# Where 32 units of the output projection stand among the steps of the last pair of delta-rule heads

## The chip, the cores and the metric

The kernel runs on the eight cores of one Trainium2 chip, and the cores do not talk to each other. Core c computes the 64 rows (tokens) 64c to 64c+63 of the result; each core sees its tokens at the end of a sequence that is padded in front, so all cores run the same program. The metric is the device time of the slowest core in microseconds (us). Engines are named as in the profile: PE (TensorE; PEld is its weight load), DVE (VectorE), ACT (ScalarE), POOL (GpSimd), and SP, whose queue issues the weight loads from HBM.

## The reference

One layer: three groups of heads side by side, a shared output projection, then a feed-forward network. Cut to its frame and to the group that matters here:

```python
u = rms_norm(h, norm_mix[l]); p = u @ w_in[l]                     # D_MODEL 2048, SEQ 512
o_fox = forgetting_attention(fq, fk, fv, log_f)                   # 6 heads of 128
o_gdn = gated_deltanet(gqkv, gz, ga, gb, ...)                     # 6 heads of 128
o_mem = memory_attention(mq, mk, mv)                              # 4 heads of 128
mix = concat([o_fox, o_gdn, o_mem]); h = h + mix @ w_out[l]       # the output projection
gate, up = split(rms_norm(h, norm_ffn[l]) @ w_gate_up[l], 2)      # FF_DIM 5632
h = h + (silu(gate) * up) @ w_down[l]

def chunked_gated_delta_rule(q, k, v, g, beta):                   # chunks of 64 tokens
    lower = where(strict, (kb @ k.T) * decay, 0); a_mat = lower + eye(64)
    sol = triangular_solve(a_mat, [vb, kb * exp(gc)])             # an inverse per chunk
    u, w = split(sol)
    def step(state, inp):                                         # a scan over 8 chunks
        v_new = u_i - w_i @ state
        o = qg_i @ state + at_i @ v_new
        state = state * exp(gl_i) + kd_i.T @ v_new
        return state, o
```

## The kernel before

Everything is FP32. The input projection runs over 16 groups of columns, one per head; while the columns of a group are multiplied, the heads whose columns are complete are refined in small pieces, called visits, that stand between the projection's matmuls. The delta-rule heads are worked in pairs, in 37 visits (GDN_VISITS). The last pair (heads 4 and 5) has no projection left beside it. Its visits, numbered 0 to 36 from here, are interleaved with the output projection instead.

The output projection is cut into 32 units (N_OUT). A unit multiplies the 64 own rows of one head's result (the tile mix) by 128x1024 of w_out: two matmuls of 512 columns (`mm_unit`, line L638; the trace records each as two, so a unit is "x4"). Units 0 to 13 make the first half of the columns for the first fourteen heads, units 14 to 27 the second half, and units 28 to 31 the two heads of the last pair. The function `out_units(v)` says which units stand in visit v: they are issued first in the visit, and then `gdn_side` issues the pair's own matmuls of that visit. PE takes its instructions strictly in this order.

The pair's own work runs through three parts:

- **Preparation, visits 0 to 6.** DVE makes the short convolution (L1526, L1530), PE in visit 3 the products of the keys (L876) and the transposed keys (L879), in visit 5 the transposed values (L887); ACT, DVE and POOL make the decay, the first 2x2 inverse and its transpose (L1505) and the scaled tiles (L1565, L1569).
- **Inverse, visits 7 to 16.** Five levels, each a chain: PE y (L899, 16 matmuls of 64 columns, 32 records), ACT copies it out (L1243), PE xy (L915), DVE subtracts (L1580) and, up to the fourth level, transposes (L1505). Level 1 also has the matmuls of L905, scaled on DVE by L1574.
- **Pass, visits 17 to 34.** It goes from the last chunk back to the first. A step is PE b (L923 for the first, L928 after), ACT copies it (L1258), PE q (L937), DVE updates (L1593, L1595). In visit 18 stand 28 further matmuls (L951), at the end the sum over all chunks (L943) and the root of the squares (L955, L956). DVE then writes the two heads' result to mix (L1611), which ends the chain.

After visit 36 (units 28 to 31) the two halves are added to the residual (L1694), transposed and normalised, and the feed-forward network runs: 264 units by the same function at L638, two units to a block of 1 MB of weights.

Weights come in blocks of 1 MB over one queue of SP, issued in program order (L594), into 22 places of SBUF. A place is loaded again when the units that read it are done, for which SP waits on the count `unit_done`: units 0 and 1 free the place extra0, units 2 and 3 extra1, and so on; units 16 to 31 stand, two by two, in big0 to big7. As SP waits in order, the load that comes after units 28 and 29 (big6) holds up all later loads.

The order is fixed by the numbers in `out_units`. Before, visits 0 to 5 have two units each (PREP_UNITS = 6), and from visit 6 on four units are spread over each seven visits.

Of the kernel before, what the change touches and what calls it, by code (L numbers as in the profile page):

```python
# [89 lines left out]
OUT_UNIT0 = N_GROUPS * UPG  # L90
OUT_VISIT0 = VPG * N_GROUPS
N_OUT = 2 * KD
PREP_UNITS = 6
GDN_VISITS = 37
N_OUT_VISITS = GDN_VISITS


def out_units(v):

    early = N_OUT - 4  # L100
    if v == N_OUT_VISITS - 1:
        return range(early, N_OUT)
    at = lambda i: 2 * i if i <= PREP_UNITS else min(early, 2 * PREP_UNITS + 4 * (i - PREP_UNITS) // 7)
    return range(at(v), at(v + 1))


# [133 lines left out]
def build(nc, x_t, x_end, mem_t, w_proj, w_out, w_gate_up, w_down, const, gate_mats, par, mask, keep, carry, gate_rows, out):  # L240
    ctx = ExitStack()
    with ctx:
# [377 lines left out]
        def _(pe):  # L620
# [370 lines left out]
            for t in range(N_OUT_VISITS):  # L991
                for j in out_units(t):
                    out_unit(j)
                for n, kind, h, v in head_visit(OUT_VISIT0 + t):
                    gdn_side(n, h, v)
# [875 lines left out]
```

## Time and profile before

| what | us |
|---|---|
| median of three runs | 941.98 (941.03 to 942.31) |
| the profiled execution's own time | 934.79 |
| its span, slowest core (core 2) | 933.0 |
| spans of cores 0 to 7 | 932.7, 932.8, 933.0, 928.9, 932.5, 929.8, 932.9, 930.0 |
| PE busy on core 2 | 809.2 (87% of the span) |
| DVE, ACT, POOL busy on core 2 | 328.0, 265.2, 58.5 |

All positions below are microseconds from the start of a core's span. On core 2 the projection's last matmul stands just before 503.3, unit 0 at 503.3, the first level of the inverse at 519.7, the first step of the pass at 545.6, the end of the chain at 572.4, the feed-forward network from 579.0 on. PE's 87% is an average over stages: which wait ends last has to be read stage by stage. In the views, "PEclk" is the granted share of the TensorE clock (1.00 is 2.4 GHz, 0.50 is 1.2 GHz), "DMA share" the mean busy share of the core's 16 DMA engines, and a bracket behind a row tells the idle time of the engine before it and who ended that.

### The profile page before, as it was taken

To read this page: it belongs to the slowest core of one execution; us is meant where nothing else is said; L and a number is where in the kernel's file an instruction comes from. 1 tells how busy PE (TensorE), PEld (TensorE's weight loads), DVE (VectorE), ACT (ScalarE), POOL (GpSimd) and SP (SyncE) were. 2 spreads that over 40 slices of the span, in tenths; PEclk is the share of its full clock that TensorE was granted. 3 is DMA by queue.
4 is the path that set the end of the run, shared out by engine and by line. 5 is a ranking of instruction groups with operands and counts; after the bars stand their busy time and mean duration, and the time that the engine had idled before them with its cause. 6 is when DMAs were issued, how large, how long until landed. Compare 5 with 4: busy or idle time off the path is not lost.

```text
span 933.0 us, 11996 instructions; the slowest of 8 cores (928.9 to 933.0 us)
## 1 busy us (share of the span) xinstructions
PE 809.2 (87%) x5022; PEld 504.2 (54%) x5022; DVE 328.0 (35%) x563; ACT 265.2 (28%) x441; POOL 58.5 (6%) x85
## 2 busy tenths in 40 slices
PE   5988899999999999999999888999976666666666
PEld 4657699888888788776776454333321111111111
DVE  4555877656745555735374412000000000000000
ACT  6655556645634345423333201100000000000000
POOL 2300100000020010101000200000000000000000
PEclk9997999999999999999999869888999999999999
DMA  9933567677633332331329999999999999999997
GB/s 278 303 93 92 147 210 212 209 249 222 222 92 102 113 103 83 113 116 56 124 82 319 340 348 323 334 346 345 332 345 348 344 333 341 348 345 332 342 345 263
DMA packets 41958, 223.76 MB, mean 240 GB/s; under 512 B 5627, under 2 KB 6011, under 8 KB 22833
## 3 DMA queue, kind: packets, MB, share of 16 engines
q1 hardware_dynamic: 38480, 218.65, 70.6%
q10 hardware_dynamic: 3425, 4.36, 1.8%
q8 instruction: 40, 0.66, 0.3%
q14 instruction: 13, 0.11, 0.0%
HBM read 222.42 MB, written 0.56 MB: 239 GB/s over the span
## 4 chain that ended last, share of the span: by engine, by line
PE 59%; DMA 30%; DVE 7%; ACT 2%; issue 1%; SPq 1%; ACTq 0%; DVEq 0%
DMA w_raw<-in_w_down 14%; PE psum L638 13%; PE psum L625 11%; PE psum L627 9%; PE psum L626 9%; DMA w_raw<-in_w_gate_up 6%; DMA big_raw<-in_w_gate_up 4%; DMA out_raw<-in_w_gate_up 4%; DMA w_raw<-in_w_proj 2%; PE psum L915 2%; PE psum L899 2%; PE psum L644 1%; PE psum L643 1%; PE psum L937 1%; DVE w_lo L1387 1%
## 5 line engine op out<-in xcount | busy, mean ns | idle before, releaser
L625 PE MATMUL psum<-x_hl,w_hi 128*128 128x512 f32 x384 | 161.1, 419 | 13.4 <-DVE x_hl L1393 9.5
L626 PE MATMUL psum<-x_hl,w_hi 128*128 128x512 f32 x384 | 152.6, 397 | 0.0
L1061 ACT ACTIVATE w_hi<-w_raw 128x1024 fp32r<-128x1024 f32 (+1 forms) x128 | 117.9, 921 | 100.6 <-PE psum L644 45.9
L1387 DVE TENSOR_TENSOR w_lo<-w_raw,w_hi 128x1024 fp32r<-128x1024 f32 x88 | 107.8, 1226 | 57.6 <-ACT w_hi L1061 57.2
L1706 DVE TENSOR_TENSOR act_prod<-psum,work 128x256 f32<-128x256 f32 x11 | 4.7, 424 | 318.2 <-ACT work L1367 318.2
L625 PEld LDWEIGHTS psum<-x_hl,w_hi 128*128 128x128 f32 x384 | 73.8, 192 | 33.4 <-issue 15.1
L627 PE MATMUL psum<-x_hl,w_lo 128*128 128x512 f32 x224 | 90.1, 402 | 0.0
L1362 ACT ACTIVATE work<-psum,small 128x512 f32<-128x512 f32 x11 | 7.6, 687 | 262.1 <-PE psum L638 262.1
L626 PEld LDWEIGHTS psum<-x_hl,w_hi 128*128 128x128 f32 x384 | 73.9, 192 | 11.7
L638 PE MATMUL psum<-big_raw,work 128*64 128x512 f32 x232 | 57.6, 628 | 22.4 <-DMA big_raw<-in_w_gate_up 22.4
L627 PE MATMUL psum<-x_hl,w_hi 128*128 128x512 f32 x160 | 62.6, 391 | 0.0
L638 PEld LDWEIGHTS psum<-big_raw,work 128*64 128x64 f32 x232 | 15.7, 142 | 63.8 <-DMA big_raw<-in_w_gate_up 35.8
L627 PEld LDWEIGHTS psum<-x_hl,w_lo 128*128 128x128 f32 x224 | 43.4, 194 | 10.0
L638 PE MATMUL psum<-big_raw,act_prod 128*64 128x512 f32 x152 | 37.6, 616 | 12.2 <-DMA big_raw<-in_w_down 12.2
L638 PE MATMUL psum<-tokens,work 128*64 128x512 f32 x136 | 34.2, 636 | 9.0 <-DMA tokens<-in_w_gate_up 9.0
L625 PE MATMUL psum<-um_hi,w_hi 128*128 128x256 f32 x128 | 38.2, 299 | 2.5 <-issue 2.1
L626 PE MATMUL psum<-um_lo,w_hi 128*128 128x256 f32 x128 | 36.1, 282 | 0.0
L627 PE MATMUL psum<-um_hi,w_lo 128*128 128x256 f32 x128 | 36.1, 282 | 0.0
L1387 DVE TENSOR_TENSOR w_hi<-w_raw,w_hi 128x512 fp32r<-128x512 f32 x40 | 28.3, 708 | 20.2 <-ACT w_hi L1061 20.2
L644 PE MATMUL psum<-w_lo,x_own 128*128 128x256 f32 x128 | 33.7, 285 | 0.0
L643 PE MATMUL psum<-w_hi,x_own 128*128 128x256 f32 x128 | 33.6, 284 | 0.0
L627 PEld LDWEIGHTS psum<-x_hl,w_hi 128*128 128x128 f32 x160 | 30.0, 188 | 6.6
(312 smaller groups left out, 1122.2 us busy)
## 6 DMA issues: line engine op xcount, KB each, us to landing
w_raw<-in_w_proj SPq DMA_DIRECT2D x108, 512.0 KB, 4.3
big_raw<-in_w_gate_up SPq DMA_DIRECT2D x29, 1024.0 KB, 33.1
big_raw<-in_w_down SPq DMA_DIRECT2D x19, 1024.0 KB, 32.2
tokens<-in_w_gate_up SPq DMA_DIRECT2D x17, 1024.0 KB, 32.2
split_raw<-in_w_gate_up SPq DMA_DIRECT2D x12, 1024.0 KB, 31.1
extra_raw<-in_w_gate_up SPq DMA_DIRECT2D x10, 1024.0 KB, 32.0
big_raw<-in_w_out SPq DMA_DIRECT2D x8, 1024.0 KB, 14.5
w_raw<-in_w_gate_up SPq DMA_DIRECT2D x8, 1024.0 KB, 32.5
```

What stands on the lines that cost most here:

```text
L625: mm(dst, ahi, bhi, start=first, stop=False)
L626: mm(dst, ahi, blo, start=False, stop=False)
L627: return mm(dst, alo, bhi, start=False, stop=last)
L638: ins = mm(acc[OWN * q:OWN * q + OWN, :], own, raw_unit(u)[:, 512 * q:512 * q + 512], start=first, stop=last)
L643: mm(dst, own, hi, start=first, stop=False)
L644: return mm(dst, own, lo, start=False, stop=last)
L899: last = mm(y_ps[s, 64 * c:64 * c + 64], coup[s, (l - 1) % 2, c], inv[s, 0, c], start=True, stop=True)
L915: last = mm(xy, yb[s, c], part(inv[s, 1, c], l, False), start=True, stop=True)
L937: last = mm(q_ps[a], kbg[s, c], b_sb[s, c], start=True, stop=True)
L1061: fn(split_slots(u)[0], raw_unit(u), ACT.Copy).then_inc(hi_done, 1)
L1362: fn(gu_tok, bank[c % 2], ACT.Copy, scale=r2).then_inc(sem("gu_copied"), 1)
L1387: tt(lo, raw_unit(u), hi.bitcast(F32), ALU.subtract).then_inc(lo_done, 1)
```

## The change

Only the table changes. Visits 0 to 6 now hold 2, 2, 2, 2, 3, 4 and 4 units, 19 in all; from visit 7 on one unit stands in each third visit (9, 12, 15, 18, 21, 24, 27, 30, 33). So 19 units stand ahead of the inverse, where 13 stood (units 0 to 11 in the preparation and unit 12 just ahead of the first level). Three units stand within the inverse instead of five, and six instead of ten from visit 17 on. The last four units stay where they were. No instruction is added or removed on any engine, and the order on DVE, ACT, POOL and SP does not change.

```diff
-PREP_UNITS = 6
+PREP_UNITS = [2, 2, 2, 2, 3, 4, 4]
 def out_units(v):
-    early = N_OUT - 4
+    early, prep, n = N_OUT - 4, sum(PREP_UNITS), len(PREP_UNITS)
     if v == N_OUT_VISITS - 1:
         return range(early, N_OUT)
-    at = lambda i: 2 * i if i <= PREP_UNITS else min(early, 2 * PREP_UNITS + 4 * (i - PREP_UNITS) // 7)
+    at = lambda i: sum(PREP_UNITS[:i]) if i <= n else min(early, prep + (i - n) // 3)
     return range(at(v), at(v + 1))
```

On PE, around the transposed values (L887) and the first level of the inverse (L899, L905, L915); a unit is a row of L638 with x2:

```order
 L638 MATMUL psum<-w_raw,mix 64x512 x4
+L638 MATMUL psum<-own_raw,mix 64x512 x4
+L638 MATMUL psum<-split_raw,mix 64x512 x2
 L887 MATMUL psum<-cst,work 128x128 x8
-L638 MATMUL psum<-own_raw,mix 64x512 x2
+L638 MATMUL psum<-split_raw,mix 64x512 x2
+L638 MATMUL psum<-big_raw,mix 64x512 x6
 L899 MATMUL psum<-work 64x64 x16
 L905 MATMUL psum<-tokens,work 64x64 x2
 L915 MATMUL psum<-work 64x32 x16
-L638 MATMUL psum<-own_raw,mix 64x512 x2
+L638 MATMUL psum<-big_raw,mix 64x512 x2
```

Six more units come ahead of the first level; behind it a unit stands as before.

On PE, levels 2 to 5 of the inverse, before:

```order
L899 MATMUL psum<-work 64x64 x16
L915 MATMUL psum<-work 64x32 x16
L638 MATMUL psum<-split_raw,mix 64x512 x2
L899 MATMUL psum<-work 64x64 x16
L638 MATMUL psum<-split_raw,mix 64x512 x2
L915 MATMUL psum<-work 64x32 x16
L899 MATMUL psum<-work 64x64 x16
L638 MATMUL psum<-big_raw,mix 64x512 x2
L915 MATMUL psum<-work 64x32 x16
L899 MATMUL psum<-work 64x64 x16
L638 MATMUL psum<-big_raw,mix 64x512 x2
L915 MATMUL psum<-work 64x32 x16
```

and the same levels now:

```order
L899 MATMUL psum<-work 64x64 x16
L915 MATMUL psum<-work 64x32 x16
L899 MATMUL psum<-work 64x64 x16
L638 MATMUL psum<-big_raw,mix 64x512 x2
L915 MATMUL psum<-work 64x32 x16
L899 MATMUL psum<-work 64x64 x16
L915 MATMUL psum<-work 64x32 x16
L638 MATMUL psum<-big_raw,mix 64x512 x2
L899 MATMUL psum<-work 64x64 x16
L915 MATMUL psum<-work 64x32 x16
```

The units between y (L899) and xy (L915) of levels 4 and 5 are gone, and of the two that stood ahead of y and xy of level 3 one is left; a unit now stands between levels 4 and 5.

On PE, the steps of the pass behind the 28 matmuls of L951, before:

```order
L951 MATMUL psum<-work 128x64 x14
L638 MATMUL psum<-big_raw,mix 64x512 x2
L928 MATMUL psum<-tokens,work 64x64 x2
L638 MATMUL psum<-big_raw,mix 64x512 x2
L937 MATMUL psum<-work 128x64 x2
L928 MATMUL psum<-tokens,work 64x64 x2
L638 MATMUL psum<-big_raw,mix 64x512 x2
L937 MATMUL psum<-work 128x64 x2
L928 MATMUL psum<-tokens,work 64x64 x2
L638 MATMUL psum<-big_raw,mix 64x512 x2
```

and now:

```order
L951 MATMUL psum<-work 128x64 x14
L928 MATMUL psum<-tokens,work 64x64 x2
L638 MATMUL psum<-big_raw,mix 64x512 x2
L937 MATMUL psum<-work 128x64 x2
L928 MATMUL psum<-tokens,work 64x64 x2
L937 MATMUL psum<-work 128x64 x2
L638 MATMUL psum<-big_raw,mix 64x512 x2
L928 MATMUL psum<-tokens,work 64x64 x2
L937 MATMUL psum<-work 128x64 x2
L928 MATMUL psum<-tokens,work 64x64 x2
```

A step was b (L928), q (L937) and at least one unit; now two units go with three steps, and some steps have none.

## Rows read from the trace of the kernel before

**Rows 1.** Busy time of engines in stretches, core 2: stretch, length, engines, PEclk, DMA, GB/s

```profile
503.00:520.00 17.00, 17.00 (x110) 7.21 (x110) 13.48 (x24) 5.76 (x11) 3.41 (x3) 0.88 1.00 332
...
680.00:920.00 240.00, 157.01 (x660) 42.96 (x656) 2.97 (x7) 7.50 (x14) 0.00 (x0) 1.00 1.00 343
```

**Rows 2.** Span and mean granted clock of the cores, here cores 0 and 2

```profile
core 0: 932.7 us, clock 0.973
...
core 2: 933.0 us, clock 0.965
```

**Rows 3.** Timeline of DVE (start, duration): end of the chain, core 0, then core 2

```profile
562.12 0.35 DVE L1611 TENSOR_TENSOR mix<-psum,tokens 128x64 f32<-128x64 f32 x2
...
572.01 0.36 DVE L1611 TENSOR_TENSOR mix<-psum,tokens 128x64 f32<-128x64 f32 x2
```

**Rows 4.** DMA issue after units 28, 29, us to landing: cores 2, 0, 6

```profile
big_raw<-in_w_down SPq DMA_DIRECT2D x1, 1024.0 KB, 6.7
...
big_raw<-in_w_down SPq DMA_DIRECT2D x1, 1024.0 KB, 14.5
...
big_raw<-in_w_down SPq DMA_DIRECT2D x1, 1024.0 KB, 11.8
```

**Rows 5.** Timeline of PE, preparation: core 2, the last row core 4

```profile
512.95 2.33 PE L638 MATMUL psum<-out_raw,mix 128*64 128x512 f32 x8
...
517.31 1.27 PE L887 MATMUL psum<-cst,work 128*128 128x128 f32 x8
...
519.72 1.30 PE L899 MATMUL psum<-work 64*64 64x64 f32 x32
...
521.34 1.12 PE L915 MATMUL psum<-work 64*64 64x32 f32 x32 [1.08 <-DVE tokens L1574]
```

**Rows 6.** Timeline of PE, inverse and start of the pass, core 2

```profile
524.34 1.15 PE L899 MATMUL psum<-work 64*64 64x64 f32 x32 [0.16 <-DVE work L1505]
526.17 1.12 PE L915 MATMUL psum<-work 64*64 64x32 f32 x32 [0.69 <-ACT work L1243]
...
533.23 1.15 PE L899 MATMUL psum<-work 64*64 64x64 f32 x32 [1.36 <-DVE work L1505]
...
539.33 1.98 PE L899 MATMUL psum<-work 64*64 64x64 f32 x32 [1.36 <-DVE work L1505]
...
545.58 0.48 PE L923 MATMUL psum<-tokens,work 64*64 64x64 f32 x4 [0.52 <-DVE work L1580]
...
551.50 1.97 PE L638 MATMUL psum<-big_raw,mix 128*64 128x512 f32 x4
```

**Rows 7.** Timeline of PE, pass, core 3

```profile
543.43 1.08 PE L638 MATMUL psum<-big_raw,mix 128*64 128x512 f32 x4
544.34 0.28 PE L928 MATMUL psum<-tokens,work 128*64 128x64 f32 x4
...
546.52 0.34 PE L928 MATMUL psum<-tokens,work 128*64 128x64 f32 x4 [0.67 <-DVE tokens L1595]
...
547.65 0.44 PE L937 MATMUL psum<-work 64*128 64x64 f32 x4
548.76 0.34 PE L928 MATMUL psum<-tokens,work 128*64 128x64 f32 x4 [0.67 <-DVE tokens L1595]
...
553.05 0.28 PE L928 MATMUL psum<-tokens,work 128*64 128x64 f32 x4
553.66 0.44 PE L937 MATMUL psum<-work 64*128 64x64 f32 x4 [0.32 <-ACT work L1258]
...
554.94 0.28 PE L928 MATMUL psum<-tokens,work 128*64 128x64 f32 x4
```

**Rows 8.** Busy time in stretches: core 4, core 2 and core 3

```profile
525.00:530.00 5.00, 3.88 (x44) 2.08 (x46) 1.13 (x2) 0.60 (x1) 1.09 (x1) 0.71 1.02 347
...
540.00:545.00 5.00, 5.00 (x61) 3.19 (x58) 0.00 (x0) 0.60 (x1) 0.00 (x0) 0.50 1.01 346
...
550.00:555.00 5.00, 4.35 (x35) 2.24 (x36) 1.42 (x6) 0.45 (x2) 0.00 (x0) 1.00 0.95 341
```

## The prediction

> **What bounds the kernel now.** I read the stretches first. From 503 to 520 us PE of core 2 is busy 17.00 of 17.00 us and the DMA share is 1.00; from 680 to 920 the DMA share is still 1.00, but PE is busy only 157 of 240 us [rows 1]. So the end of the kernel goes at the pace of the weight loads, and PE is late only in the stage that the change touches. The cores confirm it. The pair's chain ends at 562.5 us on core 0 and at 572.4 on core 2 [rows 3], 9.9 us apart, and yet the two cores end 0.3 us apart [rows 2]. A chain that ends later costs nothing as long as the load queue does not run empty.
>
> How much later is that? The load into the place of units 28 and 29 waits for those units, which come right behind the chain, and every later load stands in line behind it. It landed 6.7 us after its issue on core 2, 14.5 on core 0, 11.8 on core 6 [rows 4]. The 6.7 us are what it takes with hardly anything left ahead of it in the queue. So core 2 had no lead left, core 0 had 14.5 - 6.7 = 7.8 us, core 6 5.1 us. I call this the lead. What the chain loses beyond it is lost at the end, one for one, since behind it the loads run at the full DMA rate and cannot catch up [rows 1].
>
> **The change part by part.** No instruction is added or removed; 15 units move ahead of other PE work, and nothing moves on DVE, ACT, POOL or SP.
>
> *Ahead of the inverse.* Six more units (19 instead of 13) stand before the first level. Four units and nothing else lie between 512.95 and 517.31 on core 2, 1.09 us each at the granted clock of this stage; at the full clock a unit takes 0.91 (543.43 to 544.34) [rows 5, 7]. PE is busy throughout [rows 1], and the first level at 519.72 has no idle time in front of it [rows 5]: nothing hides the units. That makes 6 x 1.09 = 6.5 us on cores 0 to 3. On core 4 (as on 6), which is at the full clock here, PE waits 1.08 us for DVE inside level 1 [rows 5]; the longer preparation covers about 1.0 of that: 6 x 0.91 - 1.0 = 4.5 us.
>
> *Within the inverse.* A unit ahead of y lies under the transpose on DVE (PE waits there 1.36 us without one), one between y and xy lies under ACT's copy, for which PE waits 0.69 [rows 6]; there 0.91 to 1.08 us of unit [rows 7] stick out by 0.2 to 0.4. Three stood there, one is left: 2 x 0.3 = 0.6 us gained.
>
> *In the pass.* With a unit between b and q a step takes 2.24 us (546.52 to 548.76), with one ahead of b 1.89 (553.05 to 554.94). Without a unit it takes the two bare halves, 553.05 to 553.66 and 547.65 to 548.76: 0.61 + 1.11 = 1.72 [rows 7]. Before, the six steps were two of 2.24, one with both kinds (2.24 + 0.17), three of 1.89: 12.6. Now two of 2.24, two of 1.89, two of 1.72: 11.7. Gain 0.9 us. The unit dropped behind the 28 matmuls lay under the copies: 0.
>
> *Loads.* Units 12 to 26 end earlier, so their places are loaded earlier; but the queue is full then and already moves at a share of 1.00 [rows 1]: 0. Units 28 and 29 follow the chain.
>
> Sum with the clock as before: 6.5 - 0.6 - 0.9 = 5.0 us later on cores 0 to 3, 3.0 on cores 4 to 7. The loads' lead swallows that on core 0 (7.8) and core 6 (5.1), not on core 2.
>
> *The clock.* It fell from 1.00 (2.4 GHz) to 0.50 (1.2 GHz) on every core during the inverse. Core 4 shows the usual case, a mean of 0.71 from 525 to 530 [rows 8]: a short low stretch, about one level long. On core 2 it stayed at 0.50 from the fourth level into the pass [rows 8]. In each case PE had just done small matmuls with no unit for the better part of a level. In the pass of core 3, where a unit stands in every step, about 2 us apart, it kept 1.00 [rows 8]. After the change the distance from unit to unit is one and a half levels (about 6.5 us at 4.45 a level) in the inverse, and in the pass, by the halves above, 2.7 to 3.1 us at the full clock. These are distances at which the clock fell before, in the inverse surely, in the pass probably; and core 2 shows that small matmuls with single units between them need not bring it back.
>
> What a low clock costs: a level without a unit is y, copy, xy, DVE. At 0.50, y takes 1.98, and I take xy, of as many matmuls, at the same: 1.98 + 0.69 + 1.98 + 1.36 = 6.0 us against 4.45, the mean of the two from 524.34 to 533.23 [rows 6], so 1.6 us each and about 9 for a whole inverse with its three units. For the pass: its start takes 5.92 us at 0.50 (545.58 to 551.50, PE hardly waiting) [rows 6], half of it at 1.00: 2.9. The last sum over the chunks is like the 28 matmuls in that start: estimated 2. Five units at 1.97 instead of 1.08 [rows 6, 7]: 4.5. The b and q matmuls of six steps: estimated 2. Together 11.4 us. Bounds: 0 and 9 + 11.4 = 20.4 us, less what the core paid before, about 1.7 on ordinary cores and 7.4 on core 2 (two levels, the start of the pass, a unit or two).
>
> I take two levels low (3.3) and nine tenths of the pass (10.2), nearer to core 2's stretch than to core 4's since the units are now further apart than on either. That is 13.5 - 1.7 = 11.8 more on an ordinary core. Beyond the lead: core 0 5.0 + 11.8 - 7.8 = 9.0 us, core 6 3.0 + 11.8 - 5.1 = 9.7, core 2 5.0 + 13.5 - 7.4 - 0 = 11.1. The slowest core counts: about 10 us. The profiled execution took 934.79 us with a span of 933.0, the median of the runs is 941.98; I add the difference to the median: **952.0 us**. For the page: chain end near 576 to 581 on most cores, span near 943.
>
> **A rule that speaks against the fall of the clock.** Core 4's clock fell although no idle time of PE in these rows is over 1.4 us [rows 5, 6, 8]. The Trainium skill (TensorE: Matmul & The Clock Gate, HAM oscillation) names as the rule only that long idle gaps between bursts of matmuls must be avoided. By that rule the clock would have stayed at 1.00 here before and would stay there now, and the time would be that of the first rival. The trace disagrees for this stage: the clock fell without such a gap.
>
> **The rivals.** *The lead swallows it (same, 0.21).* The clock does no worse than before, as the dense units ahead of the inverse and a lucky position of the rest let it recover within a level. Then the chain ends 3 to 5 us later, under the lead on all cores but one like core 2: 942.0 us, or 947 where such a core appears, which I count as slower. For it: ordinary cores recovered at once. Against: their next unit was close, and two of five units are gone from the inverse, four of ten from the pass. It decides at a chain end of about 570 us on cores 0, 1, 2, 4 and 6; cores 3, 5 and 7 end 3 us earlier and have as much more.
>
> *The clock is low through nearly everything (inside the forecast).* 5.0 + 20.4 - 1.7 - 7.8 = 15.9 us on core 0: 957.9.
>
> *Faster (0.06).* If in runs without the profiler the queue ran empty already, and the clock with units spread as before was mostly low, then five-odd units that no longer stick out at 0.50 (each 1.97 - 0.69 = 1.3 us) would give 6.5 us back against the 6.5 of the preparation, and the level-1 wait on cores 4 to 7 another 1: at best 940. For it only the 7.2 us between the profiled execution and the median, which no row explains; against it the full queue [rows 1].
>
> That the units do not move is excluded by the order of PE's instructions.
>
> **How the numbers follow.** Slower by over 0.2% (1.9 us, about what a measurement of this kernel can tell from no change): the forecast at 952 with its milder and harsher cases, 944 to 958, 0.73. Within 0.2%: 0.21. Faster: 0.06. The range goes from 942.0, the middle of the second case, to 958: it leaves out 0.10 + 0.06 below and some 0.03 above.
>
> **What would show it.** The first level of the inverse at 526 on core 2, 522 to 523 on the others: right for the preparation. PEclk of 0.50 to 0.8 in the stretches from 530 to 570 on most cores: right for the clock; 1.00 there means the first rival. The load behind units 28 and 29 at 6.5 to 7 us from issue to landing on all the slow cores, and the DMA share below 0.9 for some 10 us around 580: right for the lead. If the chain ends before 570 everywhere and the span is still 943, the bound is not the queue and the reasoning falls; if the chain ends at 578 and the span stays 933, the lead was larger than the landing times told.

## The result, and the profile after

The changed kernel takes **951.21 us** (950.01 to 953.18, four runs), the one before in the same comparison 941.64 (941.03 to 942.31): a ratio of 1.0104, 95% interval 1.0085 to 1.0122, so about 9.6 us slower. The forecast was 952.0. The profiled execution took 953.18 with a span of 951.4 on core 4, 18.4 us above the span of before; why that is more than 9.6 is taken up below. In the last of the four runs two cores took hardly longer than before, 933.3 us (core 3) and 934.8 (core 7), at mean granted clocks of 0.990 and 0.981; the other six took 940.8 to 948.2 at 0.957 to 0.971. So what costs the time is not on every core of every run.

The page, first: PEclk and DMA in 40 slices of the span (23.3 us each before, 23.8 after), the kernel before and then the changed one.

```profile
PEclk9997999999999999999999869888999999999999
...
DMA  9933567677633332331329999999999999999997
...
PEclk9998999999999999999999656999999999999999
...
DMA  9933476677533415232259995999999999999997
```

There are two new things to see: three slices in a row with PEclk at 5 or 6, from 523 to 595 us, where before one slice had 6, and one slice, at 571 to 595, in which the DMA engines are busy only half of the time. After that they are full again to the end, so what was lost there stays lost. Core 2 in the stretches of [rows 1], with four others between (stretch, length, PE, PEld, DVE, ACT, POOL busy, PEclk, DMA share, GB/s):

```profile
503.00:520.00 17.00, 17.00 (x114) 7.22 (x112) 13.41 (x23) 5.76 (x11) 3.41 (x3) 1.00 1.00 328
...
540.00:550.00 10.00, 8.78 (x104) 5.77 (x102) 2.24 (x4) 0.82 (x2) 0.00 (x0) 0.50 0.99 342
550.00:560.00 10.00, 8.29 (x54) 5.34 (x52) 1.45 (x5) 0.99 (x3) 0.00 (x0) 0.50 1.00 338
...
570.00:580.00 10.00, 8.57 (x54) 5.70 (x50) 0.47 (x2) 0.79 (x4) 0.00 (x0) 0.50 0.66 218
580.00:590.00 10.00, 8.27 (x29) 2.81 (x30) 3.09 (x7) 2.13 (x6) 0.41 (x2) 0.64 0.34 93
680.00:920.00 240.00, 153.04 (x640) 41.57 (x640) 2.54 (x6) 6.42 (x12) 0.00 (x0) 1.00 1.00 337
```

The preparation ran at 1.00, where it had 0.88 before; the whole pass ran at 0.50 (1.2 GHz); then, from 580 to 590, the weight loads move at about a third of their rate (93 GB/s, DMA share 0.34). From 550 to 560 all eight cores show 0.50. The end of the chain, core 0, then core 2 [rows 3], and from issue to landing the load behind units 28 and 29, core 2, then core 0 [rows 4]:

```profile
576.08 0.36 DVE L1611 TENSOR_TENSOR mix<-psum,tokens 128x64 f32<-128x64 f32 x2
...
581.22 0.36 DVE L1611 TENSOR_TENSOR mix<-psum,tokens 128x64 f32<-128x64 f32 x2
```

```profile
big_raw<-in_w_down SPq DMA_DIRECT2D x1, 1024.0 KB, 6.1
...
big_raw<-in_w_down SPq DMA_DIRECT2D x1, 1024.0 KB, 4.8
```

Core 0 had 14.5 us there before; now its load finds the queue as empty as core 2's. The spans of cores 0 and 2 (932.7 and 933.0 in [rows 2]) follow:

```profile
core 0: 942.4 us, clock 0.970
...
core 2: 948.6 us, clock 0.962
```

PE on core 2, the end of the preparation and the inverse [rows 5, 6], then the pass [rows 7]: start, duration, what, idle time before it.

```profile
518.47 2.75 PE L638 MATMUL psum<-big_raw,mix 128*64 128x512 f32 x12
521.15 1.15 PE L899 MATMUL psum<-work 64*64 64x64 f32 x32
...
522.99 1.12 PE L915 MATMUL psum<-work 64*64 64x32 f32 x32 [0.43 <-ACT work L1243]
524.05 1.08 PE L638 MATMUL psum<-big_raw,mix 128*64 128x512 f32 x4
...
527.31 1.12 PE L915 MATMUL psum<-work 64*64 64x32 f32 x32 [0.69 <-ACT work L1243]
529.80 1.97 PE L899 MATMUL psum<-work 64*64 64x64 f32 x32 [1.36 <-DVE work L1505]
531.70 1.97 PE L638 MATMUL psum<-big_raw,mix 128*64 128x512 f32 x4
...
555.12 0.48 PE L928 MATMUL psum<-tokens,work 128*64 128x64 f32 x4 [0.73 <-DVE work L1604]
...
558.60 0.48 PE L928 MATMUL psum<-tokens,work 128*64 128x64 f32 x4 [0.67 <-DVE tokens L1595]
```

The same 32 small matmuls take 1.15 us at 521 and 1.97 at 530, behind a level that held no unit. The clock then stays low to 587. A step of the pass with a unit between its halves takes 3.48 us (555.12 to 558.60) instead of the 2.24 of [rows 7].

Where the time went, by part of the chain (from unit 0 to the first level; to the first step of the pass; to the end of the chain). The ranges are over the eight cores. The first three columns are differences of times in PE's and DVE's timelines; the last is the time in this stretch at a granted clock of 0.50.

| | preparation | inverse | pass | at 0.50 |
|---|---|---|---|---|
| before | 15.6 to 16.4 | 23.5 to 25.9 | 22.3 to 26.8 | 3.4 to 6.8; core 2: 20.8 |
| after | 19.7 | 23.9 to 27.3 | 32.6 to 33.2 | 42.0 to 52.6 |

The pass has fewer units in it than before and takes 9.3 to 10.9 us more on every core but core 2, where it had been partly at 0.50 before (6.4 more).

### The profile page after: what moved, and what is told of

Same layout as the page of the kernel before. It is cut to its first block, busy times and chain, and to the rows that moved or that the text cites. A ratio compares the mean times of both kernels' runs of the same rounds, so it can differ in the third digit from the quotient of the medians.

```text
span 951.4 us, 11996 instructions; the slowest of 8 cores (942.4 to 951.4 us)
## 1 busy us (share of the span) xinstructions
PE 808.3 (85%) x5022; PEld 506.8 (53%) x5022; DVE 327.7 (34%) x563; ACT 264.9 (28%) x441; POOL 61.5 (6%) x85
## 4 chain that ended last, share of the span: by engine, by line
PE 56%; DMA 34%; DVE 7%; ACT 2%; issue 1%; SPq 1%; ACTq 0%; DVEq 0%
PE psum L625 11%; PE psum L627 9%; PE psum L626 9%; PE psum L638 9%; DMA w_raw<-in_w_down 7%; DMA w_raw<-in_w_gate_up 6%; DMA big_raw<-in_w_gate_up 4%; DMA split_raw<-in_w_gate_up 4%; DMA out_raw<-in_w_gate_up 4%; DMA own_raw<-in_w_down 4%; DMA split_raw<-in_w_down 3%; PE psum L915 2%; PE psum L899 2%; DMA w_raw<-in_w_proj 2%; PE psum L644 1%; PE psum L643 1%
## 5 line engine op out<-in xcount | busy, mean ns | idle before, releaser
L638 PE MATMUL psum<-big_raw,work 128*64 128x512 f32 x232 | 54.7, 601 | 23.4 <-DMA big_raw<-in_w_gate_up 23.4
L638 PE MATMUL psum<-big_raw,act_prod 128*64 128x512 f32 x152 | 36.7, 601 | 14.7 <-DMA big_raw<-in_w_down 14.7
L638 PEld LDWEIGHTS psum<-big_raw,work 128*64 128x64 f32 x232 | 15.1, 136 | 62.5 <-DMA big_raw<-in_w_gate_up 37.1
L638 PE MATMUL psum<-tokens,work 128*64 128x512 f32 x136 | 32.3, 601 | 11.2 <-DMA tokens<-in_w_gate_up 11.2
L1387 DVE TENSOR_TENSOR w_hi<-w_raw,w_hi 128x512 fp32r<-128x512 f32 x40 | 28.3, 710 | 20.6 <-ACT w_hi L1061 20.6
```

Source lines behind the costliest of these rows:

```text
L638: ins = mm(acc[OWN * q:OWN * q + OWN, :], own, raw_unit(u)[:, 512 * q:512 * q + 512], start=first, stop=last)
L1387: tt(lo, raw_unit(u), hi.bitcast(F32), ALU.subtract).then_inc(lo_done, 1)
```

## The experiments

A filler is two matmuls of 512 columns into a bank that nobody reads: on PE the size of a unit, and no work that anybody needs. The first four kernels ran on a chip whose times scattered; their intervals are wide, so their profiles are read rather than their ratios. The kernel before itself:

> The kernel before, unchanged, with a trace of its own. Its first profiled execution took 934.8 us, the other runs 941 to 942. Theory 1 (the pair's chain ends beyond the lead of the loads where the clock stays at 0.50): in an execution of about 941 us at least one core shows a longer low stretch between 525 and 580, a chain end at 576 to 582 us and a load behind units 28 and 29 that takes 6 to 7 us to land; an execution near 935 shows none with a chain end above 573. Theory 2 (the 7 us lie elsewhere, for example in the pace of the loads after 600 us): the chain ends at 562 to 566 on all cores and the time is 941 all the same.

Measured: ratio to the other runs of the same kernel 1.0059 (0.9936 to 1.0182). The execution took 950.1 us, and neither theory came as forecast. Spans of cores 0 and 4:

```profile
core 0: 932.5 us, clock 0.989
...
core 4: 948.3 us, clock 0.946
```

and unit 0 on PE of the same two cores:

```profile
502.86 1.51 PE L638 MATMUL psum<-extra_raw,mix 128*64 128x512 f32 x6
...
517.87 3.65 PE L638 MATMUL psum<-extra_raw,mix 128*64 128x512 f32 x16
```

Core 4 comes 15.0 us later to unit 0 and ends 15.8 later. Its own chain was at 0.50 for 17.4 us, but core 5, at 0.50 for only 0.6, comes 13.0 us later to unit 0 than core 0 and ends 14.2 later. So the slowest core of an ordinary execution can be one that is late before the stage of the change begins; the clock within the stage is not needed for that. Preparation took 15.4 us at 1.00 on all cores, with a wait of PE for DVE in front of the first level (core 0):

```profile
518.21 1.15 PE L899 MATMUL psum<-work 64*64 64x64 f32 x32 [0.70 <-DVE work L1505]
```

The inverse took 23.1 to 25.0 us on six cores, but 28.6 on core 6 and 30.4 on core 7, where the clock fell during the first level. Core 7, inverse:

```profile
516.00:547.00 31.00, 25.58 (x348) 16.79 (x348) 7.96 (x16) 4.07 (x7) 3.73 (x4) 0.65 1.00 341
```

So the clock can fall for long in the inverse of the kernel before, too.

The changed kernel with fillers in the inverse and in the pass:

```diff
+FILL_AT = {11: 1, 14: 1, 19: 1, 23: 1, 28: 1, 32: 1}
                 for j in out_units(t):
                     out_unit(j)
+                for _ in range(FILL_AT.get(t, 0)):
+                    filler()
```

> The changed kernel, and in addition six filler units (the same matmuls on constants, into a PSUM bank that nobody reads, nothing waits for them) where the change left gaps: in visits 11 and 14 of the inverse, 19, 23, 28 and 32 of the pass. PE does six units more than in either kernel, at a spacing like that of before. Theory 1 (the clock is the cause): the clock recovers as in the kernel before, the inverse takes 23 to 25 us instead of 27, the pass 23 to 26 instead of 33, the chain ends at 568 to 572, total 942 to 945, faster than the changed kernel although it does more. Theory 3 (the six units ahead of the inverse are the loss by their own time): 951 or more. Theory 4 (places freed early change the loads' pace): 951.

Measured: ratio 1.0028 (0.9921 to 1.0135), which by itself says little. The profile: inverse 21.4 to 22.0 on six cores and 25.3 on the two others (cores 2 and 3, at 0.81 from 507 to 537 us), clock at 0.50 for 0 to 20.5 us instead of 42 to 53. The pass took 22.4 us on one core and 27.0 to 30.9 on seven, more than the 23 to 26 forecast, as the clock was low at its start. From unit 0 to its end the chain takes 63.5 to 72.4 us on six cores and 77 on cores 2 and 3, against 76.8 to 80.2 in the changed kernel: more work, and on most cores a shorter chain.

The kernel before with eight fillers ahead of the last four units, which delay the end of the stage alone:

```diff
+FILL_AT = {36: 8}
```

> The kernel before with eight filler units (constants, nobody reads them) between the end of the pair's matmuls and units 28 to 31: only the end is put off, by 8 x 0.9 = 7 us at the full clock to 8 x 1.8 = 14 at the low one, less about 1.9 us in which PE waited for DVE there anyway; inverse and pass stay as before. Theory 1 (lost is what goes beyond the lead, one for one): in a core that had 5 to 8 us of lead nothing to 5 us, in a core that had none the whole 5 to 12 us; total 945 to 953. If PE's lateness at this place were hidden by the loads in all cases: 941 to 942.

Measured: ratio 0.9975 (0.9808 to 1.0142). The load behind units 28 and 29 is issued 7.3 to 9.2 us after the end of the chain instead of 2.0 to 3.8. On cores 3 to 7 that cost nothing: in the terms of the table of the lead below, their column (b) is 106.7 to 109.0, as without the fillers. On cores 0 to 2, whose inverse was long as well (26.7 to 28.6), it is 110.0 to 113.4. Core 7 had an inverse of 28.6 too, but its load was still issued in time ((a) in that table 80.5, (b) 109.0). A delay costs what exceeds the lead.

The preparation of before with the inverse and the pass as thin as in the changed kernel. Units 15 to 20 are not computed but only counted, so this kernel does less work and leaves out a part of the result (the lines that count them are not shown):

```diff
+UNITS_AT = {0: (0, 2), 1: (2, 4), ... 5: (10, 12), 7: (12, 13), 9: (13, 14),
+    12: (14, 15), 15: (21, 22), 18: (22, 23), ... 33: (27, 28), 36: (28, 32)}
```

> Preparation as in the kernel before (12 units, unit 12 ahead of level 1), but inverse and pass with units only where the changed kernel has them (visits 9, 12, 15, 18, 21, 24, 27, 30, 33). The six units left over (15 to 20) are left out, only their place in the count of finished units is kept by six matmuls of one column: the second half of the columns lacks six heads. Theory 1: less work, and yet slower than the kernel before: the clock falls in the inverse and stays at 0.50 through the pass (inverse 26 to 28 us, pass 31 to 33), the chain ends 3 to 4 us earlier than in the changed kernel, at 573 to 579, total 945 to 949. Theory 3 (the units moved ahead are the loss): 941 or less, as nothing is moved ahead and less is done.

Measured: ratio 1.0098 (0.9958 to 1.0237). Core 1, preparation, inverse and pass:

```profile
500.00:515.00 15.00, 14.99 (x102) 6.28 (x100) 11.94 (x22) 5.76 (x11) 2.67 (x3) 1.00 1.01 321
515.00:545.00 30.00, 22.90 (x350) 17.22 (x352) 8.09 (x16) 4.07 (x7) 4.01 (x4) 0.66 1.00 344
545.00:577.00 32.00, 26.28 (x148) 15.03 (x148) 4.42 (x16) 3.20 (x13) 0.00 (x0) 0.51 0.91 319
```

Pass 32.7 to 33.2 and inverse 27.7 to 29.3 on all eight cores, 45 to 53 us at 0.50. The longer preparation is gone, six units are gone, and the chain still ends at 576 to 579 on cores 0 to 5. So it is not the moved work itself that makes the pass long, but what is missing there. For the inverse this is shown less well: on the same chip two cores of the kernel before took 28.6 and 30.4 us for it with all their units.

Three kernels ran together on a chip with steadier times, where the kernel before took 939.7 us. The changed kernel:

> The changed kernel unchanged, on one chip with the two runs beside it. The clock theory (units far apart leave PE with small matmuls, the granted clock falls and stays low) expects what the changed kernel showed in its first profile: preparation 19.7 us, inverse 24 to 27, pass 33, clock 0.50 from about 530 to 587 on nearly all cores, the load behind units 28 and 29 landing 4.8 to 6.1 us after its issue, 117 to 121 us from load 116 to load 150 (106.5 to 109 on a core that keeps its lead). If the fall of the clock was an accident of one execution, some cores keep 1.00 and have a pass of 22 to 27. Second question: the loads of the feed-forward network landed 3.12 to 3.135 us apart in the first profile of the changed kernel and 3.07 to 3.10 before. If that belongs to the execution and not to the change, they come 3.07 to 3.10 apart here and the kernel is 8 to 12 us slower than before; if it belongs to the change, 3.12 again and 12 to 16 slower.

Measured: ratio 1.0112 (1.0079 to 1.0144), 10.5 us slower: the result again. Core 5:

```profile
502.00:522.00 20.00, 20.00 (x118) 8.17 (x116) 14.00 (x25) 5.76 (x11) 3.41 (x3) 0.86 1.00 341
530.00:580.00 50.00, 39.52 (x371) 24.86 (x367) 8.33 (x23) 5.13 (x16) 1.10 (x2) 0.59 0.90 307
580.00:590.00 10.00, 9.01 (x30) 3.04 (x32) 3.32 (x7) 1.46 (x5) 0.41 (x2) 0.67 0.35 117
```

Inverse 24.8 to 27.5 and pass 32.4 to 33.2 on all cores, 42 to 52 us at 0.50, the gap in the loads at the same place. The load behind units 28 and 29 lands 4.7 to 7.0 us after its issue, and where 117 to 121 us were forecast it came to 117.4 to 123.8 ((b) in the table below). Two things differ from the first profile. The preparation ran at 0.86 and took 21.4 to 23.1 us, not 19.7. And the loads of the last 300 us landed 3.08 to 3.10 us apart, as in the kernel before, not 3.10 to 3.14: that pace belonged to the one execution or its chip, not to the change.

The changed kernel with fillers in the pass alone (visits 19, 23, 28, 32):

```diff
+FILL_AT = {19: 1, 23: 1, 28: 1, 32: 1}
```

> The changed kernel with four more pairs of 512-column matmuls that compute nothing needed, in visits 19, 23, 28 and 32, thus in the pass alone; the inverse is as in the changed kernel. Clock theory: the inverse stays as there (24 to 27 us, clock down from about 530), and the pass, which now has a unit or a filler in every step or two, comes out at 27 to 31 us if the clock has to recover first, under 25 if it recovers at once; low clock 15 to 35 us instead of 42 to 52, time between before and after (+2 to +7 us). Rival, that the pass is long only because the inverse let the clock fall and wide units in it don't bring the clock back: pass 34 to 36 us (33 and the fillers' own time), +11 to +14 us.

Measured: 943.9 us, 1.0044 (1.0026 to 1.0062). Core 1, most of the inverse, then the pass; then core 3, the pass in two halves:

```profile
530.00:545.00 15.00, 11.67 (x168) 7.84 (x168) 3.01 (x6) 1.50 (x3) 1.09 (x1) 0.66 1.00 348
547.00:569.00 22.00, 18.07 (x164) 9.86 (x164) 4.86 (x18) 3.35 (x13) 0.00 (x0) 0.99 1.00 343
...
547.00:562.00 15.00, 13.97 (x70) 6.90 (x72) 2.93 (x9) 1.22 (x4) 0.00 (x0) 0.50 0.99 347
562.00:576.00 14.00, 10.62 (x96) 5.99 (x92) 2.38 (x11) 2.13 (x9) 0.00 (x0) 0.98 0.78 268
```

The inverse is about as in the changed kernel (23.1 to 25.8 us). The pass takes 22.3 to 22.4 us on three cores, where the clock was back at 1.00 some 2 us before it began, 25.5 to 25.6 on four, where it fell once more for 6.8 us, and 28.8 on core 3, which began it at 0.50 and was at 1.00 from 561.9 us on, 14.5 us into the pass. In the two profiles of the changed kernel the clock was at 0.50 within 1 us of the start of the pass and stayed there until the chain had ended, on all sixteen cores. The ratio falls from 1.0112 to 1.0044: of 10.5 us lost, four pairs of matmuls that compute nothing give back 6.4. Wide matmuls in the pass bring the clock back on five cores and keep it on three; the rival fell.

No extra work, but the units spread evenly: two each in visits 0 to 5, then one in nearly every second visit:

```diff
+UNITS_AT = {0: (0, 2), ... 5: (10, 12), 7: (12, 13), 8: (13, 14), 9: (14, 15), 11: (15, 16),
+    12: (16, 17), 14: (17, 18), 15: (18, 19), 16: (19, 20), 18: (20, 21), 19: (21, 22), 22: (22, 23),
+    24: (23, 24), 26: (24, 25), 28: (25, 26), 30: (26, 27), 32: (27, 28), 36: (28, 32)}
```

> No extra work: visits 0 to 5 hold two units each as before, then one unit each in visits 7, 8, 9, 11, 12, 14, 15, 16, 18, 19, 22, 24, 26, 28, 30 and 32, the last four in visit 36. So the preparation is that of before, no level of the inverse and no step of the pass is without a unit. Clock theory: preparation 15.4 us, inverse 21.5 to 23, pass 21 to 23, low clock under 10 us on every core, chain from unit 0 to its end 58 to 61 us (62 to 70 before, 73 to 80 after). Since the loads set the end once the chain keeps its lead, the time is that of before or up to 0.4 per cent less (0.996 to 1.000), no more. If the distance of the units does not matter for the clock, the clock falls near 540 as often as in the kernel before: low 3 to 20 us, and the chain is no shorter than 62.

Measured: 938.8 us, 0.9997 (0.9985 to 1.0008): the time of before. The pass of core 5, and the load behind units 28 and 29 on core 0:

```profile
538.00:558.00 20.00, 16.48 (x156) 9.96 (x156) 4.56 (x17) 3.32 (x13) 0.00 (x0) 1.00 1.00 346
```

```profile
big_raw<-in_w_down SPq DMA_DIRECT2D x1, 1024.0 KB, 14.3
```

Pass 20.6 to 21.0 us on all cores, all at 1.00 from 545 to 557 us; 0 to 10.2 us at 0.50 in the whole chain, which takes 58.4 to 63.9 us from unit 0 to its end, a little more than forecast. The inverse missed its forecast: 22.2 to 22.4 us on three cores, but 23.2 to 24.8 on four and 27.5 on core 3, where the clock fell although no level was without a unit. The load lands 11.8 to 17.4 us after its issue: every core keeps a lead. The two traces of the kernel before have chains of 60.9 to 72.5 us; that the chain is shorter here buys nothing. No version that ran is shown to beat the kernel before.

Last, on a third chip, which scattered again, fillers in the inverse alone:

```diff
+FILL_AT = {11: 1, 14: 1}
```

> The changed kernel with two more pairs of 512-column matmuls that compute nothing needed, in visits 11 and 14, thus in the inverse alone: the counterpart of the run with fillers in the pass alone, whose inverse took 23 to 26 us and whose pass took 22 to 26 on most cores. The pass here is that of the changed kernel. If the thin pass by itself keeps the clock low: inverse 21.5 to 25, pass 30 to 33 on most cores, low clock 25 to 45 us, +6 to +9 us on the kernel before. If the pass was slow only because the inverse handed it a low clock: pass 22 to 26, low clock under 15, +1 to +4 us.

Measured: ratio 1.0087 (0.9957 to 1.0217). Inverse 21.3 to 21.8 us at 1.00 on all cores. Then cores 0 to 5 lose the clock at 541 to 544 us, where the pass begins, and take 31.5 to 33.0 us for it, but cores 6 and 7 keep it and take 23.1 and 21.5. The pass on core 0, then on core 7, one program, 150 records of matmuls in either:

```profile
542.00:576.00 34.00, 26.95 (x150) 15.42 (x152) 5.52 (x20) 3.34 (x13) 0.00 (x0) 0.51 0.99 343
...
556.00:578.00 22.00, 15.31 (x150) 9.14 (x152) 5.17 (x20) 3.35 (x13) 0.00 (x0) 0.99 1.00 346
```

and three steps, core 0, then core 7:

```profile
548.92 0.48 PE L928 MATMUL psum<-tokens,work 128*64 128x64 f32 x4 [0.73 <-DVE work L1612]
...
552.40 0.48 PE L928 MATMUL psum<-tokens,work 128*64 128x64 f32 x4 [0.67 <-DVE tokens L1603]
...
555.58 0.43 PE L928 MATMUL psum<-tokens,work 128*64 128x64 f32 x4
...
557.69 0.48 PE L928 MATMUL psum<-tokens,work 128*64 128x64 f32 x4 [0.67 <-DVE tokens L1603]
...
568.58 3.68 PE L943 MATMUL psum<-work 64*128 64x64 f32 x32
```

```profile
560.06 0.34 PE L928 MATMUL psum<-tokens,work 128*64 128x64 f32 x4 [0.73 <-DVE work L1612]
...
562.30 0.34 PE L928 MATMUL psum<-tokens,work 128*64 128x64 f32 x4 [0.67 <-DVE tokens L1603]
...
564.22 0.28 PE L928 MATMUL psum<-tokens,work 128*64 128x64 f32 x4
...
565.94 0.34 PE L928 MATMUL psum<-tokens,work 128*64 128x64 f32 x4 [0.67 <-DVE tokens L1603]
...
572.95 2.00 PE L943 MATMUL psum<-work 64*128 64x64 f32 x32
```

This is the price of the clock by itself: 33.0 - 21.5 = 11.5 us for the pass of the changed kernel, of it 1.7 in the last sum (3.68 against 2.00). Six cores say that the thin pass loses the clock also when the inverse hands it over at 1.00; the other two say that it need not.

The changed kernel with all six fillers once more:

> The changed kernel with fillers in visits 11, 14, 19, 23, 28 and 32, again and with more rounds, since the first time the chip scattered too much for a ratio (interval 0.992 to 1.014). What is left of the change is then the preparation alone, 4.3 us longer at the full clock and near 6 at 0.81. The clock theory with the lead expects preparation 19.7 to 22, inverse 21.4 to 24, pass 22 to 27, chain end 566 to 575, the loads' queue running empty on some cores only, and +1 to +4 us. If the preparation were what costs the time and the clock not, +8 to +11 us as in the changed kernel.

Measured: ratio 0.9989 (0.9915 to 1.0064); 1 to 4 us more were forecast, and the interval is too wide to tell that from none. Preparation 19.7 us, the only part still long; inverse 21.3 to 24.6, pass 22.3 to 27.1, at 0.50 for 0.6 to 14.5 us. The chain ends at 565 to 571 on cores 0 to 5 (575 and 580 on the two that were late at unit 0).

**The lead, from all traces.** For each core take the landing of one load near the end of the projection as zero (the one into big0 for the output projection). From there, (a) to the issue of the load behind units 28 and 29, (b) to the landing of the seventh load after that one; with the third column, how long the load itself took to land. Thirteen of the 88 cores, from the load records:

| kernel, core | (a) | (b) | load |
|---|---|---|---|
| spread evenly, 1 | 68.4 | 107.9 | 17.4 |
| before, 0 | 72.1 | 108.5 | 14.5 |
| before, 6 | 73.9 | 107.3 | 11.8 |
| before + 8 fillers, 3 | 76.2 | 106.7 | 9.1 |
| before, 2 | 79.8 | 109.0 | 6.7 |
| fillers in the pass, 0 | 82.5 | 111.3 | 5.2 |
| before + 8 fillers, 0 | 83.8 | 111.8 | 4.7 |
| fillers in the inverse, 5 | 84.9 | 114.1 | 5.3 |
| thin, 0 | 88.2 | 116.7 | 4.9 |
| after, 0 | 87.9 | 116.8 | 4.8 |
| after, 2 | 90.5 | 120.6 | 6.1 |
| after, 6 | 90.8 | 120.6 | 4.9 |
| changed kernel again, 6 | 93.6 | 123.8 | 4.7 |

Up to 80.5 us, (b) lies between 105.6 and 109.5 on every core, however late the chain is. Beyond, it is 110.0 to 123.8 and rises by as much as (a) or a little more. From there to the end it is 327 to 335 us in every case.

## Why the prediction was right, and where its terms were off

The sum came out (10 us against 9.6), the mechanism too: fewer units beside small matmuls, a low clock, a lead used up, a gap in the loads, and the end later by what exceeds the lead. That the sum came so close is in part luck: the units ahead of the inverse were priced too high and the low clock too low. On core 2 the first came 3.2 us under its term and the rest 3.2 over theirs. The terms:

- **The bound and the lead: right.** From before to after, (a) grows by 15.8 us on core 0, 16.9 on core 6 and 10.7 on core 2, (b) by 8.3, 13.3 and 11.6. Swallowed were thus 7.5, 3.6 and none (-0.9), where the leads read from [rows 4] were 7.8, 5.1 and 0. On core 6 the lead was 1.5 us smaller than read. The forecast for the load itself, 6.5 to 7 us, was a little high for this profile (4.8 to 6.1); over all cores with (a) above 80.5 it takes 4.7 to 7.1, so the landing time alone tells a lead only to about 2 us.
- **Six units ahead of the inverse, +6.5 and +4.5: too large for this execution.** On the table above the preparation was 3.3 to 4.1 us longer. The step that failed is "1.09 us each at the granted clock of this stage": that clock, 0.88 over the stretch of [rows 1], is no property of the stage. It was 1.00 in the profile after, where two units take 1.72 us (504.89 to 506.61), and 0.86 on core 5 in the next one. At 1.00 in both, 15.4 against 19.7 us is +4.4: six units of 0.86 us, less the 0.70 that PE had waited in front of the first level (518.21, the kernel before on its own). The prediction saw no such wait, as it read core 2; core 4 had 0.33 us there (518.84). The wait inside level 1, from which it took 1.0 us off, went from 1.08 to 0.43, so 0.65 us were hidden there. For core 4 that leaves 3.8 - 0.65 = 3.2 of the 4.5 us. At the lower clock in both, 15.6 to 16.8 (units spread evenly, the same preparation) against 21.4 to 23.1 is +5.4 to +6.3 core by core, near the 6.5.
- **The inverse, -0.6 and two low levels, less 1.7 already paid, +1.0: too small.** It was 27.3 us on six cores; five of these had 23.5 to 24.5 before, so +2.8 to +3.8, and core 2 +1.4. On core 0 the term was right (+1.2), on core 3 it was +0.3. For the six, the step that failed is "two levels low": on core 2 levels 3, 4 and 5 ran low, which at 1.6 each is 1.6 more, and the two units among them took 1.97 instead of 1.08.
- **The pass, -0.9 and +10.2: nearly right.** It was +10.1 to +10.9 on the cores that had 22.3 to 22.5 before, against +9.3. Its full price, estimated at 11.4, was measured at 11.5 on cores 0 and 7 with fillers in the inverse. The steps at 1.00 on core 7 are 2.24, 1.92 and 1.72 us (560.06, 562.30, 564.22, 565.94), for which the prediction took 2.24, 1.89 and 1.72 from the halves of other steps. And a thin pass at 1.00, 21.5 us, is indeed 0.8 shorter than the 22.3 of before.
- **Chain and span.** The chain was forecast 16.8 us longer on core 0 and 14.8 on core 6; it was 14.9 (62.2 to 77.1) and 17.3 (62.9 to 80.2). On core 2 11.1 was forecast and 11.1 came. It ended at 576.4 to 583.1, and the clock and the DMA share fell where they should. The first level, forecast for 526 on core 2 and 522 to 523 on the others, came at 521.1 and at 519.1 to 522.6, as the preparation was priced too high. The span, 951.4 instead of 943, did not fit. On the slowest core, core 4, (b) grows by 10.4 us, from 108.4 to 118.8, which is what the chain loses beyond its lead. The rest of its 18.9 us (932.5 to 951.4) lies outside the stage: 3.1 us ahead of it, before the zero of (a) and (b), and 5.4 behind it, where the loads came 3.13 instead of 3.08 us apart over 104 loads; in the second profile of the changed kernel that pace is gone. The median rose by only 9.6, since the profiled execution before was 7 us under its own median and the one after 2 us over its own. The prediction added the 7 us to the median without a row that explains them; that this came out was luck. What makes them up on that chip stays open; in eight of the nine later traces the slowest core was late before unit 0.
- **The first rival (the lead swallows it)** needed the clock to recover. With wide matmuls put back it does, and six tenths of the loss go with four pairs in the pass (1.0044). With six pairs the chains of cores 0 to 5 end at 565 to 571. Three of these cores keep a lead (their load takes 9.0 to 12.6 us to land), and only core 1 has a (b) above 109.5 (110.5): that is what the rival would have looked like.
- **The faster rival** needed a queue that runs empty already in the kernel before. With units spread evenly the chain was short, every load had a lead, and the time stayed (0.9997), which speaks against that on this chip. In the other trace of the kernel before one core of eight had an emptied queue (core 7, (b) 110.5); it was not the slowest.
- **The rule on idle gaps.** The Trainium skill (TensorE: Matmul & The Clock Gate, HAM oscillation) asks that long idle gaps between bursts of matmuls be avoided. On core 2 after, the clock fell behind gaps of 0.69 and 1.36 us, the gaps that stand in the kernel before as well; what had changed is that the wide matmuls between them were missing. The trace disagrees again with that rule as a sufficient one: keeping to it did not keep the clock.

What is shown: that with wide matmuls in the pass the clock stays up or comes back, that the length of the pass follows the clock, and that a delay costs what exceeds the lead. A pass as thin as that of the changed kernel took 31.5 to 33.2 us on 30 of 32 cores and 21.5 and 23.1 on two; with the units of before it took 22.3 to 26.8 on all 24. What is not shown: that missing units alone make the inverse long (fillers in it gave 21.3 to 21.8 us on all eight cores, but two cores of the kernel before had a longer one with all their units); and why the clock lets go at one place rather than another.

## What to carry to other kernels

Independent wide matmuls between the small ones of a dependent chain are not only work that has to go somewhere: here they kept TensorE's clock up, and gathering them ahead of the chain made a pass some 10 us longer that at the full clock would have been 0.8 us shorter. Before moving them, price the stretch that they leave at 1.2 GHz, from a core that shows it. Then hold the chain's new end against the lead of the load queue: read the landing time of the load that waits for the chain, and count only what goes beyond.

## What had not been expected

- One program gave a pass of 33.0 us on core 0 and 21.5 on core 7 in the same execution, with the same order on PE and 1.00 up to the pass on both. Cores 6 and 7 had reached unit 0 some 14 us later (515.2 and 514.6 against 498.8 to 502.4). Whether that has to do with it was not tried.
- A kernel with six units less work (thin) had an inverse of 27.7 to 29.3 us, some 4 us longer than six of the eight cores of the kernel before on the same chip; the two others, at 28.6 and 30.4, had lost the clock in it as well.
- Seven of the eight cores of one execution took 1 to 2% longer per load than in the profile before (3.12 to 3.14 us instead of 3.07 to 3.09) for 300 us, and the same kernel did not in its second profile.
- The granted clock of the dense preparation differed between executions with the same matmuls: 1.00 on all cores in the first profile of the changed kernel, 0.86 on core 5 in the second, where all cores took longer.
